# Up-projections of the latent ranks by three passes of split operands

### What is the reference?

```python
def latent_attention(c_q, c_kv, k_rope, q_norm, w_uq, kv_norm, w_ukv, pos, chunk_ids):
    l = c_q.shape[1]
    q = to_heads(rms_norm(c_q, q_norm) @ w_uq, MLA_HEADS)
    q_nope, q_pe = q[..., :MLA_NOPE], rope(q[..., MLA_NOPE:], pos)
    kv = to_heads(rms_norm(c_kv, kv_norm) @ w_ukv, MLA_HEADS)
    k_nope, v = kv[..., :MLA_NOPE], kv[..., MLA_NOPE:]
    k_pe = rope(k_rope, pos)
    ...
```

### What was edited?

The two up-projection weights are no longer direct: they are split like other units, but only over the columns they have (1536 and 1024). The normalised latents are split as well (ScalarE after `k0`, VectorE after the sixth rotation), and the products become `mm3`. All places of `high` and `low` after them move by two, with two more `high` calls after `k1` and `k3`.

```diff
-DIRECT = (U_UQ, U_UKV, U_T1, U_T2)
+DIRECT = (U_T1, U_T2)
...
+SPLIT_COLS = {SPLIT_OF[at + u]: n for at in (0, ATTN1_AT) for u, n in ((U_UQ, UQ_COLS), (U_UKV, UKV_COLS))}
...
-        qpe, kpe, ckv, cq = carve3(2, L), carve(L), carve(L), carve3(2, L)
+        qpe, kpe, latents = carve3(2, L), carve(L), carve3(3, L)
+        ckv, cq = latents[:, 0, :], latents[:, 1:3, :]
...
                     if name == "qn0":
-                        arrived(pe, u0 + U_UQ)
-                        pe.wait_ge(c_ready, 3 * layer + 3)
-                    w = slot(u0 + U_UQ)[:, 0:UQ_COLS].rearrange("p (k c) -> p k c", k=2)
+                        pe.wait_ge(c_split, layer + 1)
+                    w = [x[:, 0:UQ_COLS].rearrange("p (k c) -> p k c", k=2)[:, :, tile * P:(tile + 1) * P]
+                         for x in split(pe, u0 + U_UQ)]
                     for k in range(2):
-                        mm(dst, w[:, k, tile * P:(tile + 1) * P], cq[:, k, f0:L], k == 0, k == 1, out_done if k else None)
+                        mm3(dst, [x[:, k, :] for x in w], [x[:, 1 + k, f0:L] for x in mla_parts[layer]], k == 0, k == 1,
+                            out_done if k else None)
...
-                used_up.append((direct_used, 1))
-                arrived(pe, u0 + U_UKV)
-                w = slot(u0 + U_UKV)
+                used_up.append((w_used, 1))
+                w = split(pe, u0 + U_UKV)
+                latent = [x[:, 0, :] for x in mla_parts[layer]]
                 for h in range(HEADS):
-                    mm(rot_bank(f"kn{h}"), w[:, h * P:(h + 1) * P], ckv, True, True, out_done)
+                    mm3(rot_bank(f"kn{h}"), [x[:, h * P:(h + 1) * P] for x in w], latent, True, True, out_done)
                 for t in range(3):
                     dst = rot_bank(f"v{t}", 512)[0:TILES[t][1], :]
-                    mm(dst, tok_rows(ckv, t), w[:, 512:1024], True, True, out_done)
-                used_up.append((direct_used, 1))
+                    mm3(dst, [tok_rows(x, t) for x in latent], [x[:, 512:1024] for x in w], True, True, out_done)
+                used_up.append((w_used, 1))
...
-                    if name in ("q1", "q3"):
-                        high(b + 5 + ["q1", "q3"].index(name))
+                    if name in ("q1", "q3", "k1", "k3"):
+                        high(b + 5 + ["q1", "q3", "k1", "k3"].index(name))
+                    if name == "k0":
+                        act.wait_ge(c_ready, 3 * layer + 3)
+                        A(mla_parts[layer][0][:, 0:3, :], latents, ACT.Copy).then_inc(c_high, 1)
...
                 rope(5)
+                low(b + 6)
+                dve.wait_ge(c_high, layer + 1)
+                high_part, low_part = [x[:, 0:3, :] for x in mla_parts[layer]]
+                V.tensor_tensor(low_part, latents, high_part.bitcast(F32), ALU.subtract).then_inc(c_split, 1)
                 rope(6)
                 rope(7)
+                low(b + 7)
                 for r in range(8, N_ROPES):
                     rope(r)
-                low(b + 6)
+                low(b + 8)
```

More of the change, by code:

```diff
@@ L272, in build @@
         rot_ready, rope_done = sem("rot_ready"), sem("rope_done")
-        c_ready = sem("c_ready")
+        c_ready, c_high, c_split = sem("c_ready"), sem("c_high"), sem("c_split")
         sc_done, sc_free, p1_ready, exp_done, p2_ready = (
@@ L1007, in high @@
                     act.wait_ge(w_used, n - HSLOTS + 1)
-                A(w_hi[:, n % HSLOTS, :], slot(UNIT_OF[n]), ACT.Copy).then_inc(split_hi, 1)
+                c = slice(0, SPLIT_COLS.get(n, UNIT))
+                A(w_hi[:, n % HSLOTS, c], slot(UNIT_OF[n])[:, c], ACT.Copy).then_inc(split_hi, 1)
             def high_half(u, j):
@@ L1131, in attention @@
                     keep(f"v{t}", vm[0:rows, t, :], rows, 512)
-                high(b + 7)
-                high(b + 8)
+                high(b + 9)
+                high(b + 10)
                 exps(0)
@@ L1141, in attention @@
                     keep(f"rv{t}", rv[0:rows, t, :], rows, 512)
-                high(b + 9)
+                high(b + 11)
                 for name in OUTS[OUTS.index("g0"):]:
@@ L1160, in attention @@
                     if name == "yM0":
-                        high(b + 10)
+                        high(b + 12)
                     elif name == "yM1":
-                        high(b + 11)
+                        high(b + 13)
                     elif name == "bM3":
@@ L1167, in attention @@
                     elif name == "sR":
-                        high(b + 12)
+                        high(b + 14)
                         act.wait_ge(rg_scaled, 2 * layer + 2)
@@ L1338, in low @@
                 dve.wait_ge(split_hi, n + 1)
-                V.tensor_tensor(w_lo[:, n % HSLOTS, :], slot(UNIT_OF[n]), w_hi[:, n % HSLOTS, :].bitcast(F32),
+                c = slice(0, SPLIT_COLS.get(n, UNIT))
+                V.tensor_tensor(w_lo[:, n % HSLOTS, c], slot(UNIT_OF[n])[:, c], w_hi[:, n % HSLOTS, c].bitcast(F32),
                                 ALU.subtract).then_inc(split_lo, 1)
@@ L1480, in attention @@
                     if h < 2:
-                        low(b + 7 + h)
+                        low(b + 9 + h)
                 normalise(0)
@@ L1485, in attention @@
                     normalise(h)
-                low(b + 9)
-                low(b + 10)
                 low(b + 11)
+                low(b + 12)
+                low(b + 13)
                 arrived(dve, u0 + U_T2)
@@ L1509, in attention @@
                 V.reciprocal(sq3[:, 2, f0:L], sq3[:, 2, f0:L]).then_inc(pack_ready, 1)
-                low(b + 12)
+                low(b + 14)
                 dve.wait_ge(silu_g, layer + 1)
@@ L1537, in attention @@
                     if d in (2, 4) or (d == 6 and layer == 1):
-                        low(b + 12 + d // 2)
+                        low(b + 14 + d // 2)
                     if layer == 0 and d == 5:
@@ L1542, in attention @@
                     row_low(1, 6)
-                    low(b + 15)
+                    low(b + 17)
                     row_low(1, 7)
```

### Where does the old version spend its time?

How to read it: one execution, slowest core, us unless ns; L and a number is a source line. 1 busy time by engine, 2 the same in 40 slices (tenths; PEclk the granted TensorE clock), 3 DMA queues, 4 the chain that set the end, 5 groups by cost and what they waited for, 6 DMA issues and landing times.

```text
span 1498.5 us, 21680 instructions
## 1 busy us (share of the span) xinstructions
PE 1480.6 (99%) x8278; PEld 1283.9 (86%) x8278; DVE 1229.7 (82%) x1061; ACT 1011.8 (68%) x946; POOL 40.5 (3%) x44
## 2 busy tenths in 40 slices
PE   9999999999999999999999999999999999999997
PEld 9879999999988878888888888888888888888886
DVE  6757777777775688988889898898889888988887
ACT  7656433333575567777777777777777777777776
POOL 0000000000000020000000000000000000001000
PEclk9999999999999999999999999999999999999999
DMA  9406544444423579999999999999999999999992
GB/s 363 151 7 246 194 178 169 169 169 169 148 93 133 197 263 407 380 358 417 377 352 399 365 363 405 384 346 400 374 368 384 400 379 353 398 369 356 421 400 98
DMA packets 65001, 445.91 MB, mean 298 GB/s; under 512 B 8153, under 2 KB 8185, under 8 KB 13104
## 3 DMA queue, kind: packets, MB, share of 16 engines
q1 hardware_dynamic: 61344, 435.13, 74.4%
q0 software_dynamic: 3456, 9.72, 2.3%
q10 hardware_dynamic: 144, 0.26, 0.0%
HBM read 440.11 MB, written 7.37 MB: 299 GB/s over the span
## 4 chain that ended last, share of the span: by engine, by line
PE 92%; DVE 5%; ACT 2%; issue 1%; DMA 0%; DVEq 0%; SPq 0%; ACTq 0%
PE bank L521 89%; PE bank L525 3%; DVE w_lo L1339 1%; DVE scratch L1407 0%; ACT w_hi L1008 0%; DMA ring<-stream 0%; ACT scratch L1086 0%; ACT scratch L1085 0%; DVE scratch L1392 0%; DVE scratch L1396 0%; DVE r_row L1372 0%; DVE scratch L1403 0%; DVE scratch L1409 0%; DVE parts L1353 0%; DVE w_lo L1684 0%
## 5 line engine op out<-in xcount | busy, mean ns | idle before, releaser
L521 PE MATMUL bank<-w_hi,parts 128*128 128x512 f32 x2688 | 725.4, 391 | 1.9 <-DVE w_lo L1684 1.9
L1684 DVE TENSOR_TENSOR w_lo<-ring,w_hi 128x2048 fp32r<-128x2048 f32 x285 | 653.3, 2293 | 84.3 <-ACT w_hi L1233 74.9
L1233 ACT ACTIVATE w_hi<-ring 128x2048 fp32r<-128x2048 f32 x285 | 546.9, 1919 | 168.1 <-PE bank L521 139.1
L521 PEld LDWEIGHTS bank<-w_hi,parts 128*128 128x128 f32 x2688 | 500.3, 188 | 103.7 <-DVE w_lo L1684 2.3
L521 PE MATMUL bank<-parts,w_hi 128*128 128x272 f32 (+1 forms) x2240 | 427.9, 289 | 2.6 <-DVE parts L1353 1.6
L521 PE MATMUL bank<-w_lo,parts 128*128 128x512 f32 x1344 | 415.0, 389 | 0.0
L521 PEld LDWEIGHTS bank<-parts,w_hi 128*128 128x128 f32 x2240 | 351.9, 188 | 5.5 <-issue 2.9
L521 PE MATMUL bank<-parts,w_lo 128*128 128x272 f32 (+1 forms) x1120 | 321.3, 287 | 0.0
L521 PEld LDWEIGHTS bank<-w_lo,parts 128*128 128x128 f32 x1344 | 252.3, 188 | 53.1
L521 PEld LDWEIGHTS bank<-parts,w_lo 128*128 128x128 f32 x1120 | 210.9, 188 | 0.3
L1339 DVE TENSOR_TENSOR w_lo<-ring,w_hi 128x2048 fp32r<-128x2048 f32 x71 | 161.3, 2288 | 45.9 <-ACT w_hi L1008 45.8
(11 more groups left out here) (191 smaller groups left out, 617.1 us busy)
## 6 DMA issues: line engine op xcount, KB each, us to landing
ring<-stream SPq DMA_DIRECT2D x356, 1024.0 KB, 6.6
hT<-stream SPq DMA_DIRECT2D x48, 1024.0 KB
ring<-stream SPq DMA_DIRECT2D x6, 512.0 KB, 6.8
ring<-stream SPq DMA_DIRECT2D x2, 976.0 KB, 4.7
ring<-stream SPq DMA_DIRECT2D x2, 768.0 KB, 11.4
c_sb<-consts SPq DMA_DIRECT2D x1, 1136.0 KB, 13.1
hT<-h SPq DMA_DIRECT2D x4, 272.0 KB, 5.9
ring<-stream SPq DMA_DIRECT2D x2, 544.0 KB, 6.1
```

Of the source, the lines that this page charges most:

```text
L521: return release(nc.tensor.matmul(dst, lhsT, rhs, start=start, stop=stop), inc)
L1233: A(w_hi[:, n % HSLOTS, :], moe_slot(m), ACT.Copy).then_inc(split_hi, 1)
L1684: V.tensor_tensor(w_lo[:, n % HSLOTS, :], moe_slot(m), w_hi[:, n % HSLOTS, :].bitcast(F32), ALU.subtract).then_inc(split_lo, 1)
```

### How fast was the old version?

| | |
|---|---|
| median of 3 timed runs | 1503.39 us (1501.73 to 1503.72) |
| profiled execution, its own time | 1500.31 us, span 1498.5 us |
| busy: TensorE matmul / weight load | 99% / 86% |
| busy: VectorE / ScalarE | 82% / 68% |
| granted TensorE clock | 0.998 |
| high part of a 128x2048 unit (ScalarE) | mean 1.91 us |
| low part of a 128x2048 unit (VectorE) | mean 2.29 us |

### What did the forecast say?

It took TensorE and ScalarE, which empties the four rotating banks, to share the limit; late operands and bank copies cost 2 x 2.3 = 4.6 us over the known 1503.39 us, giving 1,508.0 us, range 1,503.5 to 1,511.5.

### Faster or slower?

Run time went up by 0.53%.

| | before | after |
|---|---|---|
| median | 1501.27 us, 6 runs (1500.04 to 1503.72) | 1509.07 us, 6 runs (1507.67 to 1511.50) |
| ratio | | 1.0053, 95% interval 1.0041 to 1.0066 |
| profiled execution | 1500.31 us, span 1498.5 | 1511.39 us, span 1509.6 |
| busy: TensorE / VectorE / ScalarE | 1480.6 / 1229.7 / 1011.8 us | 1483.8 / 1237.5 / 1018.4 us |
| granted TensorE clock | 0.998 | 0.993 |

The kernel became slower by 7.8 us. The six runs of before include the three of the page before, so their median is 1501.27 us here and not 1503.39.

What follows compares the result with a forecast made beforehand.

Steps and rivals of the forecast that it cites:

- slower: The predicted side for the whole kernel: 1,508.0 us, chance 0.72, against same 0.2 and faster 0.08.
- this wait: Second layer: the first query product waits for VectorE's low parts until about 439.4 us instead of 435.4.
- the clock: An idle stretch of 4 us might lower TensorE's granted clock for a while, adding a few us.
- The sum without the clock: Each of the two layers loses 2.3 us and nothing later gives it back: 4.6 us.
- the last key products and the values: Second layer: the fourth key product and the values follow at about 446.9 to 448.9 us, against 446.65 before.
- The way by which the sum got there: Second layer: ScalarE's 1.9 us retention copy waits for the first query product, so its later copies begin 3.4 us later.
- The gain of three passes: Up-projections: products take about 8.2 us, gaining 2 to 3 us a layer if operands and banks were ready.
- The way to a faster kernel: Extra splits fit VectorE's and ScalarE's waits, latents split early: 2.8 us gained a layer, 1,497.8 us; faster had chance 0.08.

### Why was the prediction right on the side and short on the size?

- The forecast was slower, 1508.0 us, 4.6 us above the 1503.39 us known for before. Measured were 1509.07 us, 7.8 us above the 1501.27 us of before in its six runs. That the two times themselves lie only 1.1 us apart is luck: the higher figure for before hid 2.1 us of the 3.2 us by which the loss was too small.
- The main cause is that the first query product now waits for two more operations of VectorE, the low part of the query weights (1.75 us) and of the latents (1.00 us), which stand behind the sixth rotation. TensorE is idle for 4.14 us in the first layer and 3.91 us in the second, where before it went straight on from the last key projection. In the first layer 1.4 of the 4.14 us pass until the sixth rotation ends and the rest is these two operations. The forecast had this wait at 4.0 us and was right. It was tested in a kernel whose clock was kept up by matmuls of ones in the wait. With 1.47 us of VectorE's work ahead of the product left out, the stage (from the latent scaling to the first score product) became 1.46 and 1.45 us shorter in the two layers, and the loss against before went from 4.6 to 2.0 us.
- The step that failed is the clock: the forecast named it as a possible few us and left it out of the sum. It was the second cause. In both layers the granted clock fell to 0.50 during the wait. The query products then ran 0.68 us apart instead of 0.38 in the first layer. With matmuls of ones in the wait and nothing else changed, the clock stayed at 1.00 and the kernel took 1506.34 us, 4.6 us above before: 3.2 of the 7.8 us were the clock. The Trainium skill describes this pattern in "TensorE: Matmul & The Clock Gate", section "HAM oscillation — how this bites in real kernels": a wait for operands before each block of matmuls lets the engine drop to its lower level, and the block starts cold. This trace agrees; here the operands come from VectorE and not from a transfer.
- The sum without the clock was 4.6 us. The kernel whose clock did not fall lost 4.6 us by its median, within an interval of 2.9 to 6.6 us, but 5.8 us by its two stages, so the agreement is in part luck. In its first layer the query copies began 3.7 us later than before, where the forecast had 3.4, and the last key products and the values gave back 0.8 us of that, where it had 1.1.
- The way by which the sum got there was in part wrong. It went through ScalarE: a 1.9 us copy of another unit, queued before the query outputs and started only by the first query product, was to push all bank copies back. The copy does wait like that. But with it moved behind the key products the kernel took 1510.60 us, and with the clock kept up as well 1506.34 us, the same as without moving it; the stages of the two layers became 0.65 us shorter by it. The copy lies almost wholly inside the 2.8 us in which ScalarE, without it, waits for the first three query outputs. The chain is VectorE, then the first product, then ScalarE's run.
- The gain of three passes was put at 2 to 3 us a layer if all were ready. With the clock kept up and the copy moved, a kernel with its products put back to fp32 was 1.3 us a layer slower by the stages. The Trainium skill says in "FP8 and Floating Point Precision", section "TensorE Precision Notes", that true fp32 takes four passes through the array. This case's traces have 14 fp32 products of 272 columns in 6.68 us, 0.48 us each, against 0.38 for three passes, and so agree. But ScalarE's bank copies, an unbroken run of 6.4 us before, set the pace in most of the stage, so most of the faster query products are off the path. In the first layer 0.5 us were gained up to the third query output and 0.8 us with the last key products and the values.
- The way to a faster kernel, in which the extra splits fit into the idle time of VectorE and ScalarE, did not happen. ScalarE is idle for 4.6 us up to the first key copies, but it spends them waiting for VectorE, and VectorE is busy from the latent scaling to the split but for one gap of 0.53 us.
- The sum of the causes, by the stages of the two layers, against before: 8.9 us, of which 3.2 are the clock, 0.65 the queued copy, 2.9 the part of the query weights' low part that was left out (1.47 us a layer), and 2.2 remain. The latents' split (1.0 us of VectorE in each layer) is in that rest, less what the passes give back; it was not tried alone.

### What carries over to other kernels?

Before work is moved from TensorE to its helpers to save passes, find which engine's chain ends last in front of the first product. Here VectorE's serial work and then ScalarE's bank copies set the stage, so the cheaper products saved 1.3 us a layer, and of the 2.75 us of preparation the 1.47 us that were left out for a trial came back in full. An idle gap made in TensorE can be priced twice: its length, and then the products behind it at the lower clock (here 3.2 us for two gaps of about 4 us). When one edit returns nothing, look whether the engine it freed then waits for something else before a queue is blamed.

### What did the runs show of the hardware?

The clock does not follow from the length of a wait alone. It fell at all four traced waits of 3.9 to 4.1 us (the kernel after, and the same with ScalarE's copy moved), but not at the same point: 1.9 to 2.6 us after TensorE went idle in three of them, and in the fourth, the first layer with the copy moved, only about 0.8 us after the products had started again at 52.41 us:

```profile
52.00:53.00 1.00, 0.58 (x5) 1.00 1.08 131
53.00:57.00 4.00, 4.00 (x22) 0.57 0.55 232
```

In the kernel of before with an added wait it stayed full through 2.84 us in one layer and fell in 2.62 us in the other. In the profiled execution of after it also fell behind a wait of 1.90 us in the first expert. All kernels have a wait of 1.84 to 1.93 us there, and of the eight profiled executions four passed it at full clock, that of before among them. The stretches of after at this place:

```profile
555.00:559.00 4.00, 2.10 (x10) 1.00 0.76 317
559.00:563.00 4.00, 4.00 (x13) 0.57 0.93 301
```

The time of single executions goes with the clock: those of the kernel before at a mean granted clock of 0.998 took 1500.3 to 1501.2 us and those at 0.996 took 1503.6 to 1504.7 us. Where the clock fell in the executions without a trace is not shown, and what decides it was not tried.

In the kernel of before with an added wait the clock also fell at about 114 us, after a stretch in which TensorE was busy all the time, in the end with fp32 products of only 32 and then 16 rows:

```profile
108.00:112.00 4.00, 4.00 (x21) 1.00 0.00 0
112.00:116.00 4.00, 3.89 (x19) 0.73 0.27 63
```

That execution took about 1.6 us longer than the one of before from the first scores to the second layer's stage, and why the clock fell there stays open.
